# Constant products issued ahead of TensorE's waits in the mixer, and page expansions in two PSUM banks instead of three

## The diff under test

A function `keep_busy(n)` issues n products of the constant identity matrix with 64 columns of ones into the first 64 columns of bank 7, which nothing reads from there. It is called at 18 places of each layer's mixer (four products after each of the eight steps of the HGRN2 loop), 152 products for each layer. The page expansions of `score` and their readers on ScalarE alternate between banks 4 and 5, where before they went round 4, 5 and 7; the wait on `att_sq` ahead of an expansion moves accordingly from the third expansion before it to the second.

```diff
--- before.py
+++ after.py
@@ -1015,6 +1015,11 @@
                     ins.then_inc(turned, 1)
 
 
+                    def keep_busy(n):
+
+                        for _ in range(n):
+                            mm(bank[7][:, 0:64], c("ident"), c("ones")[:, 0:64], start=True, stop=True)
+
                     def turn(b):
 
                         g, bb = divmod(b, GRP)
@@ -1038,9 +1043,9 @@
                         pe.wait_ge(att_q, at(att_q, b + 1))
                         for i in range(NPG):
                             n = 8 * b + i
-                            if i >= 3:
-                                pe.wait_ge(att_sq, at(att_sq, n - 2))
-                            mm(bank[(4, 5, 7)[n % 3]][:, 0:288], latT[:, i], wkq, start=True, stop=True).then_inc(att_k, 1)
+                            if i >= 2:
+                                pe.wait_ge(att_sq, at(att_sq, n - 1))
+                            mm(bank[4 + n % 2][:, 0:288], latT[:, i], wkq, start=True, stop=True).then_inc(att_k, 1)
 
                     def soft_turn(g):
                         pe.wait_ge(soft_dve, at(soft_dve, 5 * g + 1))
@@ -1088,6 +1093,7 @@
                     ins.then_inc(ssd_pe, 1)
                     pe.wait_ge(mla_dve, at(mla_dve, 10))
                     turn(0)
+                    keep_busy(8)
                     pe.wait_ge(silu_conv, at(silu_conv, 1))
                     pe.wait_ge(ssd_dve, at(ssd_dve, 2))
                     for cc, (t0, L) in enumerate(TC):
@@ -1115,7 +1122,9 @@
                     for b in range(NB):
                         ins = pe.transpose(bank[1 + b // 4][:, (b % 4) * P:(b % 4 + 1) * P], ssd_state[:, 1, b], c("ident"))
                     ins.then_inc(ssd_pe, 1)
+                    keep_busy(8)
                     turn(1)
+                    keep_busy(12)
                     pe.wait_ge(ssd_dve, at(ssd_dve, 5))
 
                     def new_states(j):
@@ -1157,6 +1166,7 @@
                     value(0)
                     value_taken(0)
                     turn(2)
+                    keep_busy(28)
                     score(2)
                     pe.wait_ge(lru_act, at(lru_act, 3))
                     pe.wait_ge(lru_dve, at(lru_dve, 2))
@@ -1179,6 +1190,7 @@
                             e = ehg[d % 2][:, j].rearrange("p (b t) -> p b t", t=BLK)
                             ins = mm(bank[2 * (d % 2) + j][:, 0:n * (BLK - d)], c("ones64"), e[:, :, d:BLK], start=True, stop=True)
                         ins.then_inc(hg_bc, 1)
+                        keep_busy(4)
                         if d == 1:
                             score(3)
                         if d == 4:
@@ -1212,11 +1224,13 @@
                     pe.wait_ge(hg_dve, at(hg_dve, 3))
                     block_sums(0).then_inc(hg_pe, 1)
                     value(1)
+                    keep_busy(14)
                     pe.wait_ge(hg_dve, at(hg_dve, 5))
                     block_sums(1).then_inc(hg_pe, 1)
                     value_taken(1)
                     turn(4)
                     score(4)
+                    keep_busy(14)
                     turn(5)
                     pe.wait_ge(hg_dve, at(hg_dve, 7))
                     block_sums(2).then_inc(hg_pe, 1)
@@ -1246,6 +1260,7 @@
                         if i < len(tail_steps):
                             ada_turn(tail_steps[i])
 
+                    keep_busy(20)
                     soft_turn(2)
                     soft_spread(2)
                     out_norm(0)
@@ -1497,7 +1512,7 @@
                         for i in range(NPG):
                             n = 8 * b + i
                             ac.wait_ge(att_k, at(att_k, n + 1))
-                            src = bank[(4, 5, 7)[n % 3]]
+                            src = bank[4 + n % 2]
                             o.go(f(sqk[:, i // 2, (i % 2) * 256:(i % 2) * 256 + 256], src[:, 0:256], ACT.Square))
                             o.go(f(sraw[:, i], src[:, 256:288], ACT.Copy))
                             o.tell(att_sq)
```

## The computation

```python
def layer(x):
    x = x + 0.5 * g1 * swiglu(modulate(rms_norm(x, norm_ffn1), sh1, sc1), w_ffn1_in, w_ffn1_out)
    u = modulate(rms_norm(x, norm_mix), sh2, sc2) @ w_in
    y = concat(ssd_mixer(u_a), rglru_mixer(u_b), hgrn2_mixer(u_c), mla(u_d, latent_pages, rope_pages))
    x = x + g2 * (rms_norm_per_head(y, out_norm) @ w_out)
    return x + 0.5 * g3 * swiglu(modulate(rms_norm(x, norm_ffn2), sh3, sc3), w_ffn2_in, w_ffn2_out)
# mla, for the sample sequences: every cached latent (128 numbers) is expanded by w_ukv into
# keys of 4 heads x 64; their squares give the norms by which the scores are divided
```

## Where the time went without the edit

| | |
|---|---|
| device time, median of 3 runs | 1918.91 us (1913.8 to 1921.98) |
| the profiled execution | 1922.25 us, span 1920.6 us |
| TensorE busy | 1722.7 us, 90% of the span |
| VectorE busy | 957.4 us, 50% |
| ScalarE busy | 610.7 us, 32% |
| mean granted TensorE clock | 0.923 of full speed |
| chain that ended last | TensorE 79%, VectorE 14%, ScalarE 4% |

### Its profile

The page is one execution under the profiler, slowest core; times in us unless marked ns, Lnnn a source line. Parts: engine busy times, 40 slices in busy tenths (PEclk is TensorE's granted clock), DMA queues, the critical chain, the costliest instruction groups (busy, mean ns, idle before and its releaser), DMA issues.

```text
span 1920.6 us, 27613 instructions
## 1 busy us (share of the span) xinstructions
PE 1722.7 (90%) x11256; PEld 1477.6 (77%) x11256; DVE 957.4 (50%) x1729; ACT 610.7 (32%) x972; POOL 236.5 (12%) x434
## 2 busy tenths in 40 slices
PE   5999999999767788999989999999977577899998
PEld 3999996667545557999979999967755465699998
DVE  3544432465776645344445444246667745444443
ACT  2433321033241324333334333111434223333331
POOL 7000003500044000000000000061004310000000
PEclk8999999999776799999999999999987677999999
DMA  9566647862011253554443554482301123435541
GB/s 319 186 198 201 210 145 216 277 207 87 1 53 42 93 207 117 167 164 153 155 156 132 175 160 153 146 254 87 101 15 43 33 62 132 132 132 175 165 148 67
DMA packets 206271, 272.00 MB, mean 142 GB/s; under 512 B 11778, under 2 KB 182238, under 8 KB 206144
## 3 DMA queue, kind: packets, MB, share of 16 engines
q1 hardware_dynamic: 188240, 236.90, 37.6%
q0 software_dynamic: 17904, 33.33, 6.1%
HBM read 264.68 MB, written 5.50 MB: 141 GB/s over the span
## 4 chain that ended last, share of the span: by engine, by line
PE 79%; DVE 14%; ACT 4%; issue 1%; DMA 1%; SPq 0%; ACTq 0%; DVEq 0%
PE bank L782 16%; PE bank L784 16%; PE bank L783 16%; PE bank L913 10%; PE bank L1294 4%; PE bank L1043 2%; PE bank L719 2%; PE bank L1209 2%; DVE sq L2254 2%; PE bank L709 1%; ACT sqk L1501 1%; DMA ring<-in_w_ada_dram 1%; DVE big L1980 1%; DVE zs L1613 1%; DVE big L2206 1%
## 5 line engine op out<-in xcount | busy, mean ns | idle before, releaser
L784 PE MATMUL bank<-hT_r,ring_r 128*128 128x320 f32 x1408 | 440.6, 313 | 0.0
L784 PEld LDWEIGHTS bank<-hT_r,ring_r 128*128 128x128 f32 x1408 | 267.6, 190 | 0.0
L1621 DVE TENSOR_TENSOR ring_r<-ring,lat_pages_r 128x2048 fp32r<-128x2048 f32 (+1 forms) x68 | 151.4, 2230 | 160.4 <-ACT lat_pages_r L1320 160.3
L782 PE MATMUL bank<-hT_r,lat_pages_r 128*128 128x320 f32 x704 | 218.8, 311 | 13.5 <-DVE gates_r L1653 13.5
L783 PE MATMUL bank<-gates_r,lat_pages_r 128*128 128x320 f32 x704 | 219.7, 312 | 0.0
L784 PE MATMUL bank<-big_r,ring_r 128*128 128x320 f32 x704 | 218.0, 310 | 0.0
L913 PE MATMUL bank<-hT,ring 128*128 128x320 f32 x736 | 211.2, 445 | 4.7 <-DVE hT L1647 4.7
L913 PEld LDWEIGHTS bank<-hT,ring 128*128 128x128 f32 x736 | 141.9, 195 | 65.9 <-issue 12.6
L1320 ACT ACTIVATE lat_pages_r<-ring 128x2048 fp32r<-128x2048 f32 (+1 forms) x68 | 126.4, 1862 | 140.7 <-DMA ring<-in_w_ffn_in_dram 66.2
L782 PEld LDWEIGHTS bank<-hT_r,lat_pages_r 128*128 128x128 f32 x704 | 134.2, 191 | 18.5 <-issue 18.5
L783 PEld LDWEIGHTS bank<-gates_r,lat_pages_r 128*128 128x128 f32 x704 | 134.0, 190 | 0.0
(11 more groups left out here) (534 smaller groups left out, 3150.8 us busy)
## 6 DMA issues: line engine op xcount, KB each, us to landing
ring<-in_w_ffn_in_dram SPq DMA_DIRECT2D x88, 1024.0 KB, 6.2
ring<-in_w_ada_dram SPq DMA_DIRECT2D x60, 1024.0 KB, 6.1
ring<-in_w_ffn_out_dram SPq DMA_DIRECT2D x32, 1024.0 KB, 5.2
ring<-in_w_in_dram SPq DMA_DIRECT2D x22, 1024.0 KB, 7.1
sqk<-in_w_ada_dram POOLq DMA_DIRECT2D x24, 512.0 KB, 7.1
ring<-in_w_ffn_out_dram SPq DMA_DIRECT2D x16, 768.0 KB, 4.3
lat_pages<-in_cache_mla_latent_dram POOLq DMA_DIRECT2D x128, 64.0 KB, 2.2
ring<-in_w_out_dram SPq DMA_DIRECT2D x8, 1024.0 KB, 8.7
```

Source lines behind the costliest of these rows:

```text
L782: mm(out, w_h, x_h, start=start, stop=False)
L784: return mm(out, w_l, x_h, start=False, stop=stop)
L1621: go(v.tensor_tensor(slot_r(n, nk, 256), slot(n, nk, 256), w_hi_r[g % HI][:, 0:nk].bitcast(F32), ALU.subtract), w_low)
```

## On the chip

The kernel needs nearly the same time, 0.30% less.

| | median | ratio to before | 95% interval |
|---|---|---|---|
| before | 1916.71 us (14 runs) | 1 | |
| with the change | 1912.3 us (14 runs) | 0.9970 | 0.9958 to 0.9982 |

By the ratio the change saves 5.7 us, 0.30%, so it lies within half a per cent. The forecast was 17 us. The 152 products of a layer are issued in 17 calls, not 18: nine calls with 120 products outside the HGRN2 loop, and eight with the 32 inside it.

The account below looks back on a forecast made before the run. It took the mixer to be bound by a chain of waits passing between TensorE, VectorE and ScalarE, no single engine. Sum: 1919 - 26 (clock) + 7 (costs) = 1900 us, put at 1902 for VectorE's share; range 1880 to 1924 us.

Parts of the forecast that it names:

- 7 us of costs: Both mixers: products delaying the chain, 2 us a layer, plus two banks for three, 1.6 us a layer; 7 us added in all.
- What bounds the mixer: In the mixer no single engine sets the time; the chain of waits passes between TensorE, VectorE and ScalarE.
- The clock goes from 0.7 to 0.9 on 59 us of the chain: Six TensorE lines, 59 us a layer: products filling waits lift the clock, saving 22%, 13 us a layer, 26 us in all.
- The price of a product: On TensorE, a 64-column constant product takes 0.12 to 0.2 us; the 152 of a layer cost 18 to 30 us.
- The delay by the products: Where a wait in the mixer is shorter than its products, they delay the chain: estimated 2 us for each layer.
- Two banks in place of three: Score's page expansions: round trip about the same or 0.05 us more; 64 pages a layer, half on chain, 1.6 us a layer.
- The rival named: Short products do not hold the clock up; delay and two-bank tie remain, about 1930 us; slower by over 0.5%: chance 0.14.
- The 2 us that the prediction took off for VectorE's work: VectorE's untouched recurrences and reciprocals take some of the gain, moving the forecast from 1900 to 1902 us.

## Afterwards

### Why the prediction was wrong: right on the clock's direction, far too high on its size, and short on both costs

The prediction said 1902 us, 17 us under the kernel before: 26 us from a higher TensorE clock, less 7 us of costs, less a little that VectorE would keep. The change saves 5.7 us (ratio 0.9970, 0.9958 to 0.9982).

**The main cause.** The constant products outside the HGRN2 loop are worth 14.6 us: with the loop's products left out and the page expansions still in three banks the kernel took 1902.82 us, a ratio of 0.9924. The change gives most of that back in two places. The two banks alone made the kernel slower by 6.2 us (ratio 1.0032, 1.0018 to 1.0047), and the loop's products put TensorE on a stretch of the chain that VectorE had carried, 3.8 us in each layer by the traces with and without them. With the products and three banks, loop included, the kernel saves 8.0 us (0.9958); with two banks and no products in the loop 7.3 us (0.9962). The parts do not add up exactly. By the times the loop's products cost 6.5 us with three banks and 1.5 us with two, and the second is no more than its noise, so in the changed kernel itself the trace and not the time shows their cost.

**What bounds the mixer: right.** The chain passes between the three engines, and what was gained or lost hung on which of them carried a stretch: in both mixers the HGRN2 loop went over from VectorE to TensorE.

**The clock goes from 0.7 to 0.9 on 59 us of the chain: the step that failed.** The 59 us are what six lines of TensorE's work held of the chain in each layer, and at 0.9 they were to save 26 us. The granted clock over 230 us of each mixer went only from 0.76 and 0.73 to 0.82 and 0.84. With the means, 0.745 and 0.83, those 59 us shrink by a tenth, an estimate of 6.0 us for each layer and 12 us in all, not 26. That is near the 14.6 us measured without the loop's products and with three banks, where the same two stretches were granted 0.84 and 0.82 as well. The reasoning was that the slow stretches follow idle time; the rows behind it had idle time and a low clock in the same 40 us and did not show which came first. It does not explain the longest unbroken piece, the 160 small products of the HGRN2 states in each layer (320 records). In the kernel before, TensorE was busy through all of it and was granted 0.60 in the first layer and 0.50 (1.2 GHz throughout) in the second:

```profile
613.00:628.00 15.00, 15.00 (x325) 14.84 (x321) 1.72 (x4) 0.07 (x1) 7.18 (x12) 0.60 0.27 60
1536.00:1553.00 17.00, 17.00 (x319) 16.98 (x317) 1.61 (x4) 0.00 (x0) 6.46 (x11) 0.50 0.23 53
```

After the change the same products, again with TensorE busy all the time, got 0.68 and 0.63:

```profile
609.50:622.50 13.00, 13.00 (x317) 13.00 (x318) 1.71 (x3) 0.37 (x2) 6.72 (x12) 0.68 0.30 68
1532.00:1546.00 14.00, 14.00 (x321) 13.98 (x318) 1.81 (x4) 0.23 (x1) 7.74 (x13) 0.63 0.29 69
```

They fell from 14.75 to 13.37 us and from 17.17 to 13.99. There was no wait to fill inside them, and in the fastest kernel, of 1902.82 us, they took 15.43 and 14.83 us. Why their clock is what it is stays open. The Trainium skill, "TensorE: Matmul & The Clock Gate", section "What's actually happening", says that the throttled state is the default and that activity releases it; the trace agrees in direction, the mean clock of the span going from 0.923 to 0.944 with the products, but not in the 17 us above, in which a TensorE that the profile has busy throughout stayed at 1.2 GHz.

**The price of a product: half of what it is.** It was put at 0.12 to 0.2 us by scaling from transposes of 128 columns, which take 0.14 us at full and 0.25 us at half clock. A product of 64 columns takes 0.21 and 0.40 us. The profile had the reason: an f32 product leaves two MATMUL and two LDWEIGHTS records, a transpose one. Where the wait was long this cost nothing, as the 28 products in front of the third score show: at 0.21 us each they are 5.9 us, and the wait of 7.3 us there fell to 1.7.

**The delay by the products: too small, and not looked for in the loop.** It was 2 us for each layer, estimated as a whole. The loop's products alone cost 3.8: from the VectorE instruction ahead of the loop to its last step it is 30.19 us with them and 26.36 without. Of that, 1.4 us lie in the first two steps, where TensorE had no wait between the sums, and 2.4 behind them, where the kernel before took 10.42 us and the changed one 12.83. With eight products instead of four after each step the kernel took 10.4 us more than the changed one, at a mean clock of 0.949 against 0.948 over all runs. TensorE did wait in that loop before, 7.1 us in the first layer, but most of it in two waits of 2.7 and 3.0 us. The others, 0.4 and 1.0 us, were shorter than the 1.6 us of four products at the low clock, and TensorE has to finish these before it starts the next sums, also when VectorE is ready. They lifted no clock there: in the last 13 us of the loop TensorE was busy 11.59 us and granted 0.50, where the kernel before had it busy 5.68 of 10.5 us, at 0.50 too.

**Two banks in place of three: the mechanism right, the size half.** The prediction had 0.05 us a page and 1.6 us for each layer, about 3 us in all. The two banks alone cost 6.2 us. TensorE waited for ScalarE ahead of 102 of the 128 expansions instead of 40, for 66.5 instead of 32.3 us, and on the chain two pages take 1.34 us where ScalarE alone had needed 0.59 us for one, 0.08 us a page more. One score of eight pages, with a granted clock of 1.00 in both kernels, took 5.82 us with two banks and 5.29 with three.

That the third bank could not simply be kept beside the products has its ground in the Trainium skill, "PSUM — Partial Sum Buffer", section "PSUM bank collisions raise a hardware error": TensorE must not write into a bank, within the same quadrant of 32 partitions, while ScalarE is reading there, even in other columns. No run here shows it. With three banks the products wait for ScalarE's last copy out of bank 7. The kernel of 1902.82 us has that wait and pays for it: 12.7 and 8.0 us of the chain in its two mixers are constant products, and it is the fastest all the same.

**The rival named, the short products not holding the clock at all and a time of about 1930 us, did not happen.** The clock rose in every kernel with the products. That delays alone can make the kernel slower than before is seen with the two banks alone, 1923.09 us. The 2 us that the prediction took off for VectorE's work no run isolates.

### What to carry to other kernels

Put constant products only ahead of waits that the chain has and that are longer than the products at the low clock; price one by a matmul of the same type in the trace, not by a transpose. In a loop that another engine carries, with waits of a microsecond, they turn its slack into a new path: here four in each step cost 3.8 us of the chain in each layer, and the mixers were granted 0.82 and 0.84 with them and 0.85 and 0.83 without. If the fillers take a resource from real work, here a PSUM bank, price that by itself first; a wait for the last reader, though not free, was cheaper than giving up the bank (a ratio of 0.9924 against 0.9962).

### What the runs showed of the hardware

TensorE was granted 0.50 of full speed, 1.2 GHz, through 17 us in which the profile has it busy without a gap, so a full busy row is no sign of a full clock; the clock must be read in its own column. In the HGRN2 loop constant products took it from 5.68 of 10.5 us busy to 11.59 of 13, and the granted clock stayed at 0.50. And a kernel's mean clock does not rank kernels: over all their runs 0.948, 0.944, 0.946 and 0.949 went with 1912.3, 1908.83, 1902.82 and 1920.97 us.
